# Score and logit units in pairs of an upper and a lower row half

## The chip, the cores and the metric

The kernel runs on one core of a Trainium2 chip. The metric is the device time of one execution in microseconds (us). Five engines work side by side: PE (TensorE, matrix products; its weight loads are shown apart as PEld), DVE (VectorE), ACT (ScalarE), POOL (GpSimd) and SP (SyncE, which issues most of the DMA transfers). They wait for each other by semaphores only. PE writes its results to eight banks, called `ps[:, 0..7, :]`, from which ACT and DVE read.

## The reference

One layer of a decoder trunk for 256 tokens of width 1024, in float32. RMSNorm with shift and scale from a condition vector (adaLN) gives `h`. One product `z = h @ w_in` has columns for two token mixers and two gates. The part that the change touches is the sparse attention:

```
s     = einsum('bqhd,bsd->bqhs', iq, ik)            # 8 indexer heads of width 64, one shared key
score = einsum('bqh,bqhs->bqs', iw, relu(s))        # causal; top 64 keys of each query are kept
logits = einsum('bqhd,bqkd->bqhk', q, k_sel) * 64**-0.5 + bias     # 8 attention heads of width 64
p = softmax(logits);  out = einsum('bqhk,bqkd->bqhd', p, v_sel)
```

The other mixer is a gated linear recurrence (HGRN2). Both are projected, merged by sigmoid gates, projected again and added. Then a mixture of 32 experts (4 per token, each with matrices of 1024x2048 and 1024x1024) and a last norm.

## The kernel before, in words

**Stages.** Mixer first (to about 300 us), then the experts in 16 pairs. Each pair multiplies two experts' tiles on the two column halves of PE (line 1922). Weights stream through a ring of six slots in the mixer and through six slots of double size with the experts; SP issues each transfer when its slot has been read, in the fixed order of `mixer_stream`.

**z blocks.** `w_in` is cut into 21 blocks of 256 columns. A block is 16 products (`z_block`, line 1605) of 128 rows and, but for the third block, 256 columns into one bank; ACT copies the bank out (`evac_z`, line 686), counted by the semaphore `z_ready`. Block n+1 uses the other bank, and block n waits until block n-2 is copied. Blocks 3 and 7 (counted from 0) are not multiplied at one go: `z_part` (line 1644) does some of the 16 products at a time. Four stand ahead of the units, the others between them.

**Score units** (lines 1659 to 1670). The queries' 8 heads of 64 lie two by two on the 128 rows: even units read rows 0 to 63, odd units rows 64 to 127. Unit u makes two heads' products (line 1666) into bank 2 or 3 by turns; units 0 to 3 cover 128 queries and 128 keys, units 4 to 7 the other queries and 256 keys. From unit 2 on, PE waits until ACT has read unit u-2 (`relu_ready`). ACT applies ReLU (line 713), DVE adds up the scores (line 1050). After the last unit DVE picks the top 64 (lines 1062 and 1063) and adds the selection to the bias (line 1071). PE goes on with the row sums of an adaLN section (`ada(2)`, line 1548) and blocks 4 to 6.

**Logit units** (lines 1679 to 1690) have the same form with line 1686; DVE reads them (line 1083) and adds them to the bias, counted by `logit_ready`. After the last unit DVE takes maxima (lines 1092 to 1096), does an adaLN section (lines 937 and 939), the forget gates and scans (to line 1119), the division of the attention output (line 1122), and the operands of the recurrence's levels (lines 1147 to 1159). ACT takes the exponentials (lines 732 and 736), copies blocks 8 and 9 (line 703), then copies six groups of transposed probabilities (line 744), then does the forget gate's exponential and the sigmoid (lines 748 and 750).

**PE after the logits.** Blocks 8 and 9, six groups of four transposes of the probabilities (line 1700), each from the third on behind ACT's copy of the group two before it; the attention output (line 1708), block 10, transposes of the output (line 1716), block 11, and the levels of the recurrence (lines 1731 and 1740) by pairs with a block between two pairs. Level n waits for DVE's operand (`lvl_x`).

All this order is written out by hand in each engine's program; no planner moves it.

Of the kernel before, what the change touches and what calls it, by code (L numbers as in the profile page):

```python
# [88 lines left out]
def build(nc, x, c, w_ada, b_ada, norm_mix_w, w_in, hgrn_lb_logits, hgrn_norm_w, rel_bias, w_proj_a,  # L89
# [19 lines left out]
    with ctx:  # L109
# [237 lines left out]
        def tile_src(kind, n):  # L347

            if kind == "ada":
                j0, c0 = 2 * (n % 4), D * (n // 4)  # L350
                return w_ada[0].rearrange("(p j) n -> p j n", j=KC)[:, j0:j0 + 2, c0:c0 + D]
            if kind == "in":
                _, c0, w = Z_BLOCKS[n]
                return w_in[0].rearrange("(k p) n -> p k n", p=P)[:, :, c0:c0 + 256]
            if kind in ("pa", "pb"):
                w = (w_proj_a if kind == "pa" else w_proj_b)[0]
                return w.rearrange("(k p) n -> p k n", p=P)[:, :, 512 * n:512 * n + 512]
            return w_out[0].rearrange("(k p) n -> p k n", p=P)[:, :, 256 * n:256 * n + 256]

        def tile_at(kind, n):  # L360

            s, full = place[(kind, n)]
            a, w = tile_src(kind, n).shape[1:]
            return raw(s)[:, 0:a * w].rearrange("p (a w) -> p a w", a=a), raw_full[s], full
# [67 lines left out]
        def z_bank(n):  # L432

            return 6 if n == 0 else n % 2
# [190 lines left out]
        def _(a):  # L625
# [60 lines left out]
            def evac_z(n, plain=False):  # L686
                a.wait_ge(z_mm, n + 1)
                bank = ps[:, z_bank(n), :]
                kind = Z_BLOCKS[n][0]
                if kind == "IKV":  # L690
                    rows = bank[:, T:T + 144].rearrange("p (t n) -> p t n", t=TT)
                    nc.scalar.activation(z[0:64, Z_IK, 0:T], bank[64:128, 0:T], ACT.Copy)
                    nc.scalar.activation(z[64:128, Z_IK, 0:T], bank[64:128, 0:T], ACT.Copy)
                    nc.scalar.activation(z[:, Z_IK, T:T + 16].rearrange("p (t n) -> p t n", t=TT), rows[:, :, 0:8], ACT.Copy,
                                         scale=ATT_H ** -0.5 * ATT_D ** -0.5).then_inc(ik_ready, 1)
                    nc.scalar.activation(z[0:64, Z_KV, 0:T], bank[0:64, 0:T], ACT.Copy)
                    nc.scalar.activation(z[64:128, Z_KV, 0:T], bank[0:64, 0:T], ACT.Copy)
                    nc.scalar.activation(z[:, Z_KV, T:T + 128].rearrange("p (t n) -> p t n", t=TT), rows[:, :, 8:72],
                                         ACT.Copy).then_inc(z_ready, 1)
                elif kind == "GATE" and not plain:  # L700
                    nc.scalar.activation(z[:, Z_AT[n], :], bank, ACT.Sigmoid).then_inc(z_ready, 1)
                else:
                    nc.scalar.activation(z[:, Z_AT[n], :], bank, ACT.Copy).then_inc(z_ready, 1)
# [33 lines left out]
                                             bias=small[:, 40 + hd:41 + hd],  # L737
                                             accum_out=small[:, 56 + hd:57 + hd]).then_inc(probs_ready, 1)
            evac_z(8)
            evac_z(9)  # L740
            a.wait_ge(brow_out, 16)
            for u in range(6):
                a.wait_ge(pT_mm, u + 1)
                nc.scalar.activation(pT[:, u // 2, 4 * (u % 2):4 * (u % 2) + 4, :],
                                     ps[:, 2 + u % 2, :].rearrange("p (h t) -> p h t", h=4),
                                     ACT.Copy).then_inc(pT_ready, 1)
            a.wait_ge(hg_lin, 1)
            nc.scalar.activation(lx1, lx1, ACT.Exp, scale=-1.0).then_inc(hg_exp, 1)
            a.wait_ge(z_ready, 9)
# [784 lines left out]
        def _(pe):  # L1534
# [3 lines left out]
            def ada(s):  # L1538

                pe.wait_ge(acc_ready, s + 1)  # L1540
                pe.wait_ge(mod_ready, s)
                if s in (3, 4):
                    for k in range(KC):
                        last = mm(ps[:, 4, k:k + 1], acc[:, s % 2, d_cols(k)], upper[:, 1, 0:1], start=True, stop=True)
                    last.then_inc(ada_mm, 1)
                    return
                for g in range(2):
                    last = mm(ps[:, 4 + g, :], upper[:, 1, :], acc[:, s % 2, 512 * g:512 * g + 512], start=True, stop=True)
                last.then_inc(ada_mm, 1)
# [89 lines left out]
            def z_open(n):  # L1639
                _, full, at = tile_at("in", n)  # L1640
                pe.wait_ge(full, at)
                pe.wait_ge(z_ready, n - 1)

            def z_part(n, lo, hi):
                w = tile_at("in", n)[0]
                for m in range(lo, hi):
                    j, k = m // KC, m % KC
                    last = mm(ps[:, z_bank(n), T * j:T * j + T], w[:, k, P * j:P * j + P], hT[:, k, :], start=(k == 0), stop=(k == KC - 1))  # L1648
                if hi == 2 * KC:
                    last.then_inc(z_mm, 1)  # L1650
# [8 lines left out]
            for u in range(8):  # L1659
                tt, S = u // 4, (u // 4 + 1) * P  # L1660
                if u >= 2:
                    pe.wait_ge(relu_ready, u - 1)

                r, lo = u % 4, 64 * (u % 2)
                for j in range(2):
                    last = mm(ps[:, 2 + u % 2, j * S:(j + 1) * S],
                              z[lo:lo + 64, Z_IQ + r // 2, T * j + tt * P:T * j + tt * P + P],
                              z[lo:lo + 64, Z_IK, 0:S], start=True, stop=True)
                last.then_inc(score_mm, 1)
                z_part(3, 4 + 3 * u // 2, 4 + 3 * (u + 1) // 2)  # L1670
            ada(2)
            for n in range(4, 7):
                z_block(n)
# [5 lines left out]
            for u in range(8):  # L1679
                tt, S = u // 4, (u // 4 + 1) * P  # L1680
                if u >= 2:
                    pe.wait_ge(logit_ready, u - 1)

                r, lo = u % 4, 64 * (u % 2)
                for j in range(2):
                    last = mm(ps[:, 2 + u % 2, j * S:(j + 1) * S],
                              z[lo:lo + 64, Z_QB + r // 2, T * j + tt * P:T * j + tt * P + P],
                              z[lo:lo + 64, Z_KV, 0:S], start=True, stop=True)
                last.then_inc(logit_mm, 1)
                z_part(7, 4 + 3 * u // 2, 4 + 3 * (u + 1) // 2)  # L1690
            z_block(8)
            z_block(9)

# [434 lines left out]
```

## Time and profile before

| | |
|---|---|
| runs | 1232.19, 1233.46, 1233.62 us (median 1233.46) |
| the profiled execution | 1233.96 us, its span 1232.1 us |
| PE busy | 1131.0 us, 92% of the span |
| DVE busy | 392.9 us, 32% |
| ACT busy | 194.6 us, 16% |
| DMA | 467.05 MB, 379 GB/s on average |
| mean granted clock of PE | 0.98 |

The page gives busy shares over the whole span, which join stages with different limits. The views used below are: the windows (busy time of each engine in a stretch, with the granted clock of PE in parts of full speed, and the share of the DMA engines), the chain of waits (the work that ended last, in order of time), and the timelines of single engines, in which the bracket behind a line is the idle time ahead of it and what ended it. "x4" is the number of records merged into one line: a float32 product shows as two matrix records. The ends of matrix records are modelled and overlap the next start; starts are the better measure.

### The profile page before, as it was taken

The numbers are of one execution on the slowest core, as the hardware profiler recorded it, in microseconds if no ns is written. First come the engines' busy times: TensorE is split into PE (matmuls) and PEld (weight loads), VectorE is DVE, ScalarE is ACT, GpSimd is POOL, SyncE is SP. The second block draws the span as 40 slices with busy tenths as digits, with TensorE's granted clock in tenths as the row PEclk, the third lists the DMA queues.
The fourth block names the chain that finished last, engine by engine and source line by source line (L and its number), as shares of the span: only waits on it lengthen the run. The fifth ranks groups of instructions, "written<-read, shape, count | busy, mean of one in ns | idle before, by whom it ended". The sixth has DMA issues, their size and how long they took to land.

```text
span 1232.1 us, 14388 instructions
## 1 busy us (share of the span) xinstructions
PE 1131.0 (92%) x5725; PEld 579.0 (47%) x5725; DVE 392.9 (32%) x830; ACT 194.6 (16%) x417; POOL 14.4 (1%) x27
## 2 busy tenths in 40 slices
PE   7999999999999998989798979898988989897996
PEld 5877899888334242424242433324242424242432
DVE  6466992534513030303030312212130303030424
ACT  3123523102111010102020201101010101020102
POOL 0020000000000000000000000000000000000000
PEclk9999999999999999999999999999999999999999
DMA  9993763776999999999999999999999999999995
GB/s 359 325 312 108 276 205 103 273 307 267 396 410 430 410 430 432 431 429 432 431 429 432 429 431 431 430 432 431 429 432 429 431 432 429 432 430 431 426 418 228
DMA packets 71066, 467.05 MB, mean 379 GB/s; under 512 B 8532, under 2 KB 33416, under 8 KB 45560
## 3 DMA queue, kind: packets, MB, share of 16 engines
q1 hardware_dynamic: 68384, 460.11, 90.5%
q0 software_dynamic: 1616, 6.23, 1.4%
q8 instruction: 24, 0.39, 0.1%
q10 hardware_dynamic: 1032, 0.23, 0.1%
q14 instruction: 10, 0.08, 0.0%
HBM read 463.93 MB, written 2.62 MB: 379 GB/s over the span
## 4 chain that ended last, share of the span: by engine, by line
PE 73%; DMA 24%; DVE 1%; issue 1%; SPq 1%; ACT 0%; DVEq 0%; ACTq 0%
PE ps L1922 22%; DMA raw_b<-in_w_mlp_dram 22%; PE ps L1944 17%; PE ps L1625 7%; PE ps L1902 4%; PE ps L1894 3%; PE ps L1954 3%; PE ps L1787 2%; PE ps L1636 2%; PE ps L1797 2%; DMA raw_ring<-in_w_mlp_dram 2%; PE ps L1648 1%; PE ps L1740 1%; PE ps L1621 1%; DMA raw_ring<-in_w_ada_dram 1%
## 5 line engine op out<-in xcount | busy, mean ns | idle before, releaser
L1922 PE MATMUL ps<-raw_b,xs 128*64 128x512 f32 x1216 | 335.8, 609 | 47.9 <-DMA raw_b<-in_w_mlp_dram 25.1
L1922 PE MATMUL ps<-raw_ring,xs 128*64 128x512 f32 x784 | 248.0, 629 | 29.8 <-DMA raw_ring<-in_w_mlp_dram 29.8
L1922 PEld LDWEIGHTS ps<-raw_b,xs 128*64 128x64 f32 x1216 | 109.9, 140 | 262.5 <-issue 230.9
L1944 PE MATMUL ps<-raw_ring,hidden_work 128*64 128x512 f32 x752 | 219.6, 595 | 1.3 <-DVE hidden_work L1386 0.7
L1402 DVE COPY hs_lin<-ps 128x512 f32<-128x512 f32 x16 | 11.0, 690 | 532.2 <-PE ps L1922 532.2
L1922 PEld LDWEIGHTS ps<-raw_ring,xs 128*64 128x64 f32 x784 | 75.9, 144 | 117.1 <-issue 79.3
L1944 PE MATMUL ps<-raw_b,hidden_work 128*64 128x512 f32 x272 | 113.3, 595 | 0.0
L1944 PEld LDWEIGHTS ps<-raw_ring,hidden_work 128*64 128x64 f32 x752 | 67.4, 137 | 71.7 <-issue 70.1
L1625 PE MATMUL ps<-hT,raw_ring 128*128 128x256 f32 x416 | 91.4, 379 | 0.0
L843 ACT ACTIVATE h<-ps 128x512 f32<-128x512 f32 x16 | 9.6, 597 | 479.6 <-PE ps L1922 479.6
L1625 PEld LDWEIGHTS ps<-hT,raw_ring 128*128 128x128 f32 x416 | 78.6, 190 | 10.9 <-issue 0.5
L1944 PEld LDWEIGHTS ps<-raw_b,hidden_work 128*64 128x64 f32 x272 | 33.9, 137 | 70.7 <-issue 70.2
L1902 PE MATMUL ps<-ysb,st 128*128 128x512 f32 x128 | 58.6, 596 | 0.8 <-DVE ysb L1354 0.8
L939 DVE SCALAR_TENSOR_TENSOR acc<-raw_ring,cc,acc 128x1024 f32<-128x1024 f32 x40 | 51.4, 1285 | 6.9 <-DMA raw_ring<-in_w_ada_dram 5.5
L832 ACT ACTIVATE xs<-ps,ffn_col 128x128 f32<-128x128 f32 x120 | 43.5, 468 | 30.3 <-PE ps L1894 30.3
L1365 DVE TENSOR_TENSOR hidden_work<-ps,b1T 128x256 f32<-128x256 f32 x128 | 45.2, 416 | 7.4 <-PE ps L1954 6.1
L1894 PE MATMUL ps<-pick,h_parts 128*128 128x128 bf16 x720 | 42.8, 219 | 0.0
L1894 PEld LDWEIGHTS ps<-pick,h_parts 128*128 128x128 bf16 x720 | 41.6, 98 | 1.0 <-issue 0.8
L1341 DVE TENSOR_SCALAR pick_g<-iota,route 128x64 f32<-128x64 f32 x64 | 15.7, 309 | 70.5 <-PE ps L1885 70.4
L1349 DVE TENSOR_TENSOR hT<-hT,ps 128x512 f32<-128x512 f32 x56 | 35.1, 680 | 3.0 <-PE ps L1904 2.5
L1902 PEld LDWEIGHTS ps<-ysb,st 128*128 128x128 f32 x128 | 23.0, 191 | 26.3 <-issue 24.7
L1787 PE MATMUL ps<-bias,raw_ring 128*128 128x256 f32 x128 | 28.1, 380 | 0.7 <-issue 0.7
(318 smaller groups left out, 895.3 us busy)
## 6 DMA issues: line engine op xcount, KB each, us to landing
raw_b<-in_w_mlp_dram SPq DMA_DIRECT2D x88, 2048.0 KB, 17.0
raw_ring<-in_w_mlp_dram SPq DMA_DIRECT2D x87, 2048.0 KB, 16.7
raw_ring<-in_w_ada_dram SPq DMA_DIRECT2D x24, 1024.0 KB, 8.3
raw_ring<-in_w_in_dram SPq DMA_DIRECT2D x20, 1024.0 KB, 6.9
raw_ring<-in_w_mlp_dram SPq DMA_DIRECT2D x14, 1024.0 KB, 12.1
raw_b<-in_w_mlp_dram SPq DMA_DIRECT2D x6, 1024.0 KB, 11.9
raw_ring<-in_w_out_dram SPq DMA_DIRECT2D x4, 1024.0 KB, 8.6
extra_tile<-in_w_mlp_dram SPq DMA_DIRECT2D x2, 2048.0 KB, 11.9
```

The lines of the kernel that those rows point to most:

```text
L832: last = nc.scalar.activation(xs[:, k, :], ps[:, at + bank, P * (k % 4):P * (k % 4) + P], ACT.Identity, scale=ffn_col[:, 32 + k:33 + k], b ...
L939: ins = V.scalar_tensor_tensor(out=dst, in0=w[:, jj, :], scalar=cc[:, 1, j:j + 1], in1=dst, op0=ALU.mult, op1=ALU.add)
L1349: V.tensor_tensor(dst, dst, ps[:, Y_BANKS[n], :], ALU.add).then_inc(y_added, 1)
L1365: V.tensor_tensor(dst[:, 4 * hf:4 * hf + 4, half_cols(ab)], ps[:, bank + hf, :].rearrange("p (c s) -> p c s", c=4)[:, :, half_cols(ab)], b ...
L1625: last = mm(bank[:, T * j:T * j + T], w[:, k, P * j:P * j + P], hT[:, k, :], start=(k == 0), stop=(k == KC - 1))
L1636: last = mm(bank[:, T * tt:T * tt + T], hT[:, k, tt * P:(tt + 1) * P], w[:, k, :], start=(k == 0), stop=(k == KC - 1))
L1787: last = mm(ps[:, 2 * (u % 2) + bk, T * j:T * j + T], w[:, k, lo:lo + P], src[:, k, :], start=(k == 0), stop=(k == 3))
L1894: last = mm(ps[:, bank + k // 4, P * (k % 4):P * (k % 4) + P], h_parts[:, tt, part, d_cols(k)], pick[:, tt, :], start=(tt == 0 and part == ...
L1902: last = mm(ps[:, Y_BANKS[n], :], st[:, rows], ysb[:, cols], start=True, stop=not bias)
L1922: last = mm(ps[64 * ab:64 * ab + 64, nb, :], xs[:, 2 * i + j, SLOTS * ab:SLOTS * ab + SLOTS], expert_slot(slot_of(g, i, ab))[:, 2 * FF * j ...
L1944: last = mm(ps[64 * ab:64 * ab + 64, 4 + nb, :], act[:, 4 * i + j, SLOTS * ab:SLOTS * ab + SLOTS], expert_slot(slot_of(g, W1_TILES + i, ab ...
L1954: last = tr(ps[:, bank, P * c:P * c + P], hs[:, 512 * hf + c:512 * hf + 512:4], ident[:, :])
```

## The change

Three edits; every product, copy and semaphore remains, and only the order differs.

1. In the score stage `z_part(3, ...)` no longer follows each unit with one or two products. It follows units 1, 3 and 5 with four products each. The units so stand in pairs: 0 and 1, 2 and 3, 4 and 5, 6 and 7; the first of a pair reads rows 0 to 63, the second rows 64 to 127. Behind units 6 and 7 stands no product of the block, which ends before them.
2. The same in the logit stage with `z_part(7, ...)`.
3. On ACT, `evac_z(9)` moves from ahead of the six probability copies to behind them.

```diff
@@ ACT
             evac_z(8)
-            evac_z(9)
             a.wait_ge(brow_out, 16)
             for u in range(6):
                 a.wait_ge(pT_mm, u + 1)
                 nc.scalar.activation(pT[:, u // 2, 4 * (u % 2):4 * (u % 2) + 4, :],
                                      ps[:, 2 + u % 2, :].rearrange("p (h t) -> p h t", h=4),
                                      ACT.Copy).then_inc(pT_ready, 1)
+            evac_z(9)
             a.wait_ge(hg_lin, 1)
@@ PE, score units
                 last.then_inc(score_mm, 1)
-                z_part(3, 4 + 3 * u // 2, 4 + 3 * (u + 1) // 2)
+                if u in (1, 3, 5):
+                    z_part(3, 2 * u + 2, 2 * u + 6)
@@ PE, logit units
                 last.then_inc(logit_mm, 1)
-                z_part(7, 4 + 3 * u // 2, 4 + 3 * (u + 1) // 2)
+                if u in (1, 3, 5):
+                    z_part(7, 2 * u + 2, 2 * u + 6)
```

## Rows read from the trace of the kernel before

**Rows 1.** Windows: stretch, length, busy us of each engine, granted clock, DMA share, GB/s.

```profile
120.00:165.00 45.00, 44.31 (x270) 40.19 (x269) 42.65 (x53) 22.18 (x47) 0.55 (x1) 1.00 0.71 241
420.00:1200.00 780.00, 702.25 (x3560) 276.03 (x3556) 164.11 (x374) 89.89 (x197) 0.00 (x0) 0.97 1.01 430
```

**Rows 2.** Chain that ended last, in order of time: start us, us, what.

```profile
54.45 3.45 PE ps L1628 x16
...
78.47 20.72 PE ps L1625 x96
...
174.30 3.57 PE ps L1740 x32
...
418.50 18.51 DMA raw_b<-in_w_mlp_dram
```

**Rows 3.** Timeline of PE in the score stage: start us, us, what, [idle before].

```profile
63.14 0.71 PE L1666 MATMUL ps<-z 64*128 64x128 f32 x4
63.77 0.70 PE L1648 MATMUL ps<-hT,raw_ring 128*128 128x256 f32 x2
...
70.13 0.70 PE L1648 MATMUL ps<-hT,raw_ring 128*128 128x256 f32 x2
70.76 1.13 PE L1666 MATMUL ps<-z 64*128 64x256 f32 x4
...
76.59 1.88 PE L1548 MATMUL ps<-acc,upper 128*128 128x512 f32 x4
```

**Rows 4.** Timeline of PE among the expert products of one pair.

```profile
421.07 0.59 PE L1922 MATMUL ps<-raw_b,xs 128*64 128x512 f32 x1
421.08 0.59 PE L1922 MATMUL ps<-raw_ring,xs 128*64 128x512 f32 x1
421.50 0.59 PE L1922 MATMUL ps<-raw_b,xs 128*64 128x512 f32 x1
...
427.37 8.78 PE L1922 MATMUL ps<-raw_ring,xs 128*64 128x512 f32 x32 [2.69 <-DMA raw_ring<-in_w_mlp_dram]
437.15 3.22 PE L1922 MATMUL ps<-raw_b,xs 128*64 128x512 f32 x14 [0.99 <-DMA raw_b<-in_w_mlp_dram]
```

**Rows 5.** Timeline of PE from the logit stage to the levels.

```profile
100.84 0.71 PE L1686 MATMUL ps<-z 64*128 64x128 f32 x4
...
113.33 1.13 PE L1648 MATMUL ps<-hT,raw_ring 128*128 128x256 f32 x4
...
128.11 1.04 PE L1700 MATMUL ps<-ident,bias 128*128 128x128 f32 x8
...
154.73 1.95 PE L1740 MATMUL ps<-level_x 128*128 128x128 f32 x16
```

**Rows 6.** Timeline of DVE in the same stretch.

```profile
101.67 0.43 DVE L1083 SCALAR_TENSOR_TENSOR bias<-ps,bias 128x256 f32<-128x256 f32 x1 [4.10 <-PE ps L1686]
...
113.50 0.88 DVE L1083 SCALAR_TENSOR_TENSOR bias<-ps,bias 128x256 f32<-128x256 f32 x2 [0.80 <-PE ps L1686]
...
153.88 0.69 DVE L1159 TENSOR_TENSOR level_x<-z 128x512 f32<-128x512 f32 x1
```

**Rows 7.** Timeline of ACT in the same stretch.

```profile
125.43 0.57 ACT L703 ACTIVATE z<-ps 128x512 f32<-128x512 f32 x1
...
128.80 1.09 ACT L744 ACTIVATE pT<-ps 128x512 f32<-128x512 f32 x2
...
134.96 1.06 ACT L750 ACTIVATE level_x<-z 128x1024 f32<-128x1024 f32 x1
```

**Rows 8.** Timeline of DVE in the levels.

```profile
164.59 0.69 DVE L1159 TENSOR_TENSOR level_x<-z 128x512 f32<-128x512 f32 x1
...
176.19 1.50 DVE L1168 COPY_PREDICATED aT<-masks,ps 128x512 f32<-128x512 uint8 x2 [0.56 <-PE ps L1740]
```

**Rows 9.** Window of PE alone: length, busy us, granted clock, DMA share, GB/s.

```profile
428.00:429.00 1.00, 1.00 (x6) 0.50 0.99 426
```

**Rows 10.** DMA issue of 61.87 us: engine, count, KB, us to landing.

```profile
raw_ring<-in_w_in_dram SPq DMA_DIRECT2D x1, 1024.0 KB, 15.0
```

## The prediction

> **What bounds the kernel now.** I read the windows by stage first, then the chain of waits, then each engine's timeline around the change. The windows show two regimes. From 420 to 1200 us the DMA share is 1.01 and PE fills 702 of 780 us; from 120 to 165 us PE fills 44.31 of 45 us and the DMA engines are only 0.71 busy [rows 1]. The chain agrees: PE pieces through the mixer, and from 418.50 us on long pieces of the expert weights' transfer, the first of 18.51 us [rows 2]. The expert transfers start when PE gives tiles free, so the transfer-bound end keeps its length and starts when the mixer lets it: what the mixer's path gains arrives at the end whole, if the path gains it at every crossing of engines. So I work out where the path runs between the score stage (63 us) and the last levels (176 us).
>
> **The two stages on PE.** 16 records of a 128x256 product take 3.45 us, 0.2156 each, and a block product is two records, 0.431 us; 32 records of 128x128 take 3.57 us, 0.1116 each [rows 2]. A unit is four records: 0.446 us in the four units of 128 keys, 0.862 us in the four of 256. But from the first unit of 128 to the next block product 0.63 us pass (63.14 to 63.77), and from the one product at 70.13 to the unit at 70.76 also 0.63, where 0.431 would do [rows 3]. Each change between 64-row units and 128-row products costs something on its own. From the first unit at 63.14 to the row sums at 76.59 are 13.45 us [rows 3]. Work in it: 12 products x 0.431 + 4 x 0.446 + 4 x 0.862 = 10.40 us; the rest, 3.05 us, over 15 changes is 0.203 us each. The logit stage has the same form: 100.84 to the products after the last unit at 113.33 is 12.49 us [rows 5].
>
> Before, a stage has 16 changes (in and out of each unit); in pairs it has 8. That removes 8 x 0.203 = 1.62 us a stage. The number of products and units is the same.
>
> Next, the two units of a pair. The lower one uses rows 0 to 63, the upper one 64 to 127, and they write different banks. No row shows two row halves side by side. The nearest rows are the expert products on the two column halves: the product of the one half starts at 421.07 and of the other at 421.08, and the next on the first half only at 421.50 [rows 4]. So neighbours in the queue on different halves run together, and two on the same half do not. In a pair the order is four lower records, then four upper ones: only the last lower and the first upper are neighbours on different halves. I take one record saved a pair: 2 x 0.1116 + 2 x 0.2156 = 0.65 us a stage. From below the bound is no overlap and one more change at each of the 4 switches (-0.81 us); from above the whole shorter half of each pair, 2 x 0.446 + 2 x 0.862 = 2.62 us. PE's gain is then 1.62 + 0.65 = 2.27 us a stage, 4.55 us in both.
>
> The Trainium skill ("TensorEngine Tiling (Array Packing)", Key Properties) says that changing the tiling mode drains the array, but not changing the tile within a mode; this trace's 0.203 us at each change agrees with the first half. The page's table of theoretical speedup gives up to 2x for contractions of 64 or less; taken whole, it would be the upper bound above and the last rival below.
>
> **What waits for the pairs.** The third unit of a stage needs the first one's bank read. Between pairs stand 4 products and two changes, 1.72 + 0.41 = 2.13 us. The reader of a wide logit unit is DVE, 0.88 us, starting 0.17 us after the unit [rows 5, 6]; 1.05 us are hidden under 2.13 plus the second unit. Cost nothing; without the cover it would be about 1 us a pair. Weights aren't late: the tile issued at 61.87 lands 15.0 us later, at 76.9 [rows 10]; its block is the second of the three that start at 78.47 [rows 2], 6.9 us on, at 85.4.
>
> **Where the gain is cut: DVE behind the logits.** DVE starts its last logit operation at 113.50, as PE ends the last unit, and then has no idle that another engine ends until the operand of the second level, done at 153.88 + 0.69 = 154.57 [rows 6]: maxima, adaLN sums, scans, levels. PE's second level starts at 154.73 [rows 5], 0.16 us after it: the two meet with no slack, and DVE is 42.65 of 45 us busy [rows 1]. The fourth level's operand is done at 164.59 + 0.69 = 165.28 [rows 8]; only at 176.19 does DVE wait for PE again. So what counts is when the last logit unit ends, not when PE leaves the stage, and all the block products now stand ahead of that unit. Before, 15 changes and 10 of the interleaved products precede its end; after, 7 and 12. It comes 8 x 0.203 - 2 x 0.431 + 0.65 = 1.41 us earlier within its stage. But units 7 and 8 now end only 0.65 us apart (three records), and DVE needs 0.88 for the first: 0.23 us are lost. The stage gives DVE 1.18 us.
>
> The score stage gives its 2.27 us in full: DVE waited 4.10 us for the first logit unit [rows 6], and its own score work moves forward too. The path gains 2.27 + 1.18 = 3.45 us, and PE's other 1.1 us become a wait at the second level.
>
> **The moved copy.** z block 9 is copied out after the six probability copies instead of before them. Its room: the first probability copy starts at 128.80, when the first four transposes, begun at 128.11, end at about 128.7 [rows 5, 7]; up to 0.1 us for PE, which waits for DVE later: nothing. ACT's exponentials and block 8's copy end at 125.43 + 0.57 = 126.00 [rows 7]; moved by 3.45 that is 122.55, and PE comes to the transposes at 128.11 - 4.55 = 123.56, still covered by about 1 us. Behind the moved copy stand the forget-gate exponential and the sigmoid, which ended at 134.96 + 1.06 = 136.02 [rows 7]; DVE uses them some 7 us later. If that cover were gone it would cost the copy's 0.6 us.
>
> **Sum.** The profiled execution took 1233.96 us; less 3.45 it is 1230.5. The median of the runs shown, 1233.46, lies 0.5 lower: 1230.0 us, 0.28% faster. About 0.2%, 2.47 us, is what a measurement can tell from no change.
>
> **Rivals.**
> A. The halves don't overlap. For: no row shows it for rows. Against: the column halves do. The first stage gives 1.62, the second 1.62 - 0.86 - 0.02 = 0.74: 2.36 us, 1231.1 us.
> B, the other side. Switching from lower to upper half costs as much as a change. With price c, each of the 8 switches costs c on both terms: gain 2.36 - 8c. At 0.203 it is 0.7 us (1232.7); from 0.295 us on the kernel is slower; at two changes, 0.41, it loses 0.9 (1234.4). For: every other switch of row use in the stage costs 0.203. Against: the column halves switch at 0.01 us [rows 4].
> C. DVE does not hold the path (PE's start at the second level being fixed by PE alone): 4.55 us, 1228.9 us. Against: the 0.16 us above.
> D. PE's new wait at the second level lets its clock fall. After a wait of 2.69 us at 427.37 [rows 4] the granted clock was 0.50, 1.2 GHz, in the slice from 428 [rows 9]; after one of 0.99 at 437.15 [rows 4] the products ran on at full pace. Three microseconds at half clock cost about 1.6: 1231.6 us. My 1.1 us is near the harmless one.
> E. Both halves run side by side throughout: the score stage 1.62 + 2.62, the logit stage 1.62 - 0.86 + 2.62 less a full DVE operation, 0.88: 6.74 us in all, 1226.7 us. Against: the order of the queue, and rows 4's equal halves being 0.43 apart.
>
> **How the numbers follow.** Forecast 0.63, A 0.12, B 0.09, C 0.06, D 0.06, E 0.04. The range must reach A, C and D and most of B's first value: 1228.6 to 1232.7. Runs differ by about 0.7 us either way, so the forecast counts as over 0.2% in nearly 0.9 of its cases, A in a third, B not: faster 0.66, within 0.29, slower 0.05.
>
> **What would show it.** After: pairs as one piece of eight 64-row records with a change before and after only, the first upper record starting with the last lower one; row sums at about 74.3 us instead of 76.59; the first logit unit at 98.6; DVE's operand of the second level done at 151.1; before PE's second level an idle of about 1.1 us ended by DVE, at full clock. A last logit unit that does not end 3.7 us earlier would break the sum; so would a wait inside the pairs, or an expert stage that is not simply moved.

## The result and the profile after

The changed kernel takes 1225.89 us (median of 5 runs, 1225.75 to 1228.59), the one before 1233.46: ratio 0.9944, 95% interval 0.9931 to 0.9957, 7.6 us faster. Forecast were 1230.0 us and a range from 1228.6; the gain is more than twice the forecast one. The time lies below the range, nearest to rival E (1226.7). The profiled execution took 1225.75 us, its span 1223.8.

The windows that answer to [rows 1]; columns as there:

```profile
120.00:165.00 45.00, 43.28 (x267) 39.38 (x268) 42.49 (x58) 17.55 (x22) 0.56 (x1) 1.00 0.70 241
420.00:1200.00 780.00, 703.56 (x3566) 277.24 (x3564) 169.98 (x386) 90.05 (x197) 0.00 (x0) 0.97 1.01 430
```

The two regimes stay as they were: the expert stretch is as full of transfers as before (share 1.01, 430 GB/s), and in the stretch from 120 us, which holds somewhat later work now, PE is 1.0 us less busy. The chain's first long transfer answers to the last of [rows 2]:

```profile
410.55 18.64 DMA raw_b<-in_w_mlp_dram
```

It starts 7.95 us earlier than before (418.50), which is nearly the whole difference of the spans, 8.3 us. So the mixer's gain does arrive at the end, and it is made ahead of 410 us. Where, the timeline of PE shows, for [rows 3]:

```profile
61.66 0.72 PE L1666 MATMUL ps<-z 64*128 64x128 f32 x8
62.31 1.99 PE L1648 MATMUL ps<-hT,raw_ring 128*128 128x256 f32 x8
...
66.81 1.14 PE L1666 MATMUL ps<-z 64*128 64x256 f32 x8
67.89 1.99 PE L1648 MATMUL ps<-hT,raw_ring 128*128 128x256 f32 x8
...
70.88 1.98 PE L1548 MATMUL ps<-acc,upper 128*128 128x512 f32 x4
```

Eight records of 64 rows take from 61.66 to the next start at 62.31, 0.65 us; before, four took 0.63. The eight wide ones take 1.08 us; before, four took 1.06, from this line to the product at 70.13 in [rows 3]:

```profile
69.07 1.13 PE L1666 MATMUL ps<-z 64*128 64x256 f32 x4
```

The second unit of each pair costs next to nothing, 0.02 us. The same timeline, cut to the stretch from 61.6 to 61.7 us, holds two records of the pair that have started by then:

```profile
61.66 0.39 PE L1666 MATMUL ps<-z 64*128 64x128 f32 x2
```

In e4 below, where all eight records are of one half, the second starts 0.21 us behind the first. So here the first upper record starts with the first lower one, though three lower records stand between them in the queue.

From the first unit to the row sums are now 9.22 us instead of 13.45: 4.23 us less. PE from the logit stage on, for [rows 5]:

```profile
95.24 0.72 PE L1687 MATMUL ps<-z 64*128 64x128 f32 x8
...
104.54 7.17 PE L1625 MATMUL ps<-hT,raw_ring 128*128 128x256 f32 x32
...
118.46 1.04 PE L1702 MATMUL ps<-ident,bias 128*128 128x128 f32 x8
...
146.68 2.05 PE L1742 MATMUL ps<-level_x 128*128 128x128 f32 x16 [1.43 <-DVE level_x L1159]
```

The predicted wait of PE ahead of the second level is there, 1.43 us (forecast: 1.1). DVE in the same stretch and in the levels, for [rows 6, 8]:

```profile
96.06 0.89 DVE L1083 SCALAR_TENSOR_TENSOR bias<-ps,bias 128x256 f32<-128x256 f32 x2 [2.21 <-PE ps L1687]
...
104.62 1.80 DVE L1083 SCALAR_TENSOR_TENSOR bias<-ps,bias 128x256 f32<-128x256 f32 x4 [1.19 <-PE ps L1687]
...
145.93 0.69 DVE L1159 TENSOR_TENSOR level_x<-z 128x512 f32<-128x512 f32 x1
...
168.24 1.50 DVE L1168 COPY_PREDICATED aT<-masks,ps 128x512 f32<-128x512 uint8 x2 [0.56 <-PE ps L1742]
```

DVE now reads the last two units in one piece of 1.80 us, as both end together, and waits for no other engine up to the second level's operand. And ACT, for [rows 7]:

```profile
117.47 0.58 ACT L703 ACTIVATE z<-ps 128x512 f32<-128x512 f32 x1
119.15 1.09 ACT L743 ACTIVATE pT<-ps 128x512 f32<-128x512 f32 x2 [1.10 <-PE ps L1702]
...
122.95 0.59 ACT L703 ACTIVATE z<-ps 128x512 f32<-128x512 f32 x1
...
126.53 1.06 ACT L750 ACTIVATE level_x<-z 128x1024 f32<-128x1024 f32 x1
```

ACT ends block 8's copy at 117.47 + 0.58 = 118.05 and waits 1.10 us for the end of the first transposes, which PE starts at 118.46. The exponentials still have their cover, but 0.41 us of it, where about 1 us was forecast. The copy of block 9 now stands at 122.95.

### The profile page after: what moved, and what is told of

Read it like the earlier page. It is cut to its first block, busy times and chain, and to the rows that moved or that the text cites. A ratio compares the mean times of both kernels' runs of the same rounds, so it can differ in the third digit from the quotient of the medians.

```text
span 1223.8 us, 14388 instructions
## 1 busy us (share of the span) xinstructions
PE 1119.2 (91%) x5725; PEld 573.3 (47%) x5725; DVE 392.8 (32%) x830; ACT 194.4 (16%) x417; POOL 14.5 (1%) x27
## 3 DMA queue, kind: packets, MB, share of 16 engines
HBM read 463.93 MB, written 2.62 MB: 381 GB/s over the span
## 4 chain that ended last, share of the span: by engine, by line
PE 69%; DMA 25%; DVE 4%; issue 1%; SPq 1%; ACT 0%; DVEq 0%; ACTq 0%
PE ps L1924 22%; DMA raw_b<-in_w_mlp_dram 22%; PE ps L1946 17%; PE ps L1625 7%; PE ps L1904 4%; PE ps L1896 3%; PE ps L1956 3%; PE ps L1789 2%; PE ps L1799 2%; DMA raw_ring<-in_w_ada_dram 2%; DMA raw_ring<-in_w_mlp_dram 2%; PE ps L1648 1%; PE ps L1742 1%; DVE acc L939 1%; PE ps L1621 1%
```

## The experiments

Two distances compare traces whatever the start of the execution: A from the first product of block 3 to the row sums (score stage), B from the row sums to the first product of the recurrence's output at line 1759 of the kernel before (logit stage and levels). All are worked out from starts in PE's timelines.

| kernel | A, us | B, us | median, us | before in the same comparison | ratio, 95% interval |
|---|---|---|---|---|---|
| before | 15.32 | 127.67 | | | |
| changed | 11.09 | 125.43 | 1225.89 | 1233.46 | 0.9944 (0.9931 to 0.9957) |
| e1 score stage only | 11.14 | 127.79 | 1229.68 | 1233.58 | 0.9970 (0.9958 to 0.9982) |
| e2 logit stage only | 15.32 | 125.30 | 1231.35 | 1233.58 | 0.9983 (0.9974 to 0.9993) |
| e3 copy only | 15.32 | 127.67 | 1233.93 | 1233.58 | 1.0004 (0.9994 to 1.0014) |
| e4 pairs of one half | 13.65 | 127.23 | 1231.31 | 1233.58 | 0.9984 (0.9975 to 0.9993) |
| e5 changed, again | 11.09 | 125.41 | 1227.03 | 1233.78 | 0.9940 (0.9925 to 0.9954) |
| e6 both halves in each unit | 12.81 | 125.12 | 1228.13 | 1233.78 | 0.9953 (0.9939 to 0.9967) |
| e7 last unit earlier | 11.08 | 123.74 | 1224.55 | 1233.78 | 0.9918 (0.9900 to 0.9935) |
| e8 block 12 first | 12.83 | 123.56 | 1224.61 | 1233.78 | 0.9918 (0.9901 to 0.9936) |
| e9 e7 and e8 | 11.09 | 123.61 | 1225.26 | 1233.47 | 0.9931 (0.9918 to 0.9944) |
| e10 fours | 10.47 | 122.86 | 1224.16 | 1233.47 | 0.9921 (0.9908 to 0.9934) |
| e11 fours, two and two | 11.78 | 124.17 | 1226.55 | 1233.47 | 0.9946 (0.9932 to 0.9959) |
| e12 e8 again | 11.08 | 123.56 | 1224.98 | 1233.47 | 0.9933 (0.9920 to 0.9946) |

In e8's profiled execution the first four products of block 3 took 3.6 us instead of 1.9, at a granted clock of 0.50 (1.2 GHz) from 60.5 to 63.8 us; that is its A, and e12 shows the kernel without it.

After the result three theories stood: (1) the halves of a pair run side by side for their whole length, and DVE cuts the logit stage's part; (2) the forecast's single record; (3) the pairs save their changes only, and the rest is the start of the execution.

**e1 to e3: the three edits alone.** The edits are the three of the change, one at a time.

> Pairs in the score stage alone; logit stage and copy as before. Theory 1, the two halves of a pair run side by side for their whole length: PE leaves the stage 8 x 0.203 + 2.62 = 4.24 us earlier and nothing takes it back, 1229.2 us from 1233.46. Theory 2, one record of overlap a pair (the forecast): 2.27 us, 1231.2. Theory 3, the pairs save the changes only and the rest of the 7.6 us came from the start of the execution: 1.62 us, 1231.8.

Measured: 3.9 us faster, A 4.18 us shorter; B is 0.12 us longer, about 0.1 of it in the row sums behind the last unit. Theory 1.

> Pairs in the logit stage alone. Theory 1: PE leaves the stage 4.24 us earlier, but DVE's last logit operation only 1.62 - 0.86 + 2.62 - 0.88 = 2.5 us, and DVE sets the path: 1231.0 us, with a PE wait of about 1.5 us ahead of the second level. If PE set the path: 1229.2. Theory 2: 1.18 us, 1232.3.

Measured: 2.2 us faster, B 2.37 us shorter, and PE's wait for the level operand is 1.41 us. Theory 1 with DVE on the path: PE leaves the stage about 4 us earlier and keeps 2.4.

> Only the copy of block 9 moved behind the six probability copies. Both theories: no change, within 0.1 us (1233.4). A rival in which the copy holds the transposes' path: up to 0.6 us faster.

Measured: no change (1.0004, interval across 1); A and B are those of before to the hundredth. The transposes' wait for ACT stays too:

```profile
129.51 1.12 PE L1700 MATMUL ps<-ident,bias 128*128 128x128 f32 x8 [0.40 <-ACT pT L743]
```

It is a loop between ACT's copies and PE's transposes, and the copy of block 9 was not in it. Nor, by the sums, does it matter in the changed kernel: e1 and e2, which leave it where it was, together shorten A by 4.18 and B by 2.25 us, the changed kernel 4.23 and 2.24.

**e4: pairs without two halves.** The order of the heads changes on PE and, alike, on DVE, in both stages; shown is the edit on PE:

```diff
-                r, lo = u % 4, 64 * (u % 2)
+                r = (0, 2, 1, 3)[u % 4]
+                lo = 64 * (r % 2)
```

> The changed kernel, but each pair takes two units of the same row half (heads' order permuted on PE and DVE alike); changes and products between pairs are as in the changed kernel, no two halves stand side by side. Theory 1: the overlap's 2.62 us a stage go: score stage 1.62, logit stage 1.62 - 0.86 - 0.02 = 0.74, 2.4 us faster than before, 1231.1. Theory 3 (changes alone count): as fast as the changed kernel, 1225.9. Theory 2: 1231.1 as well, against 1230.0 for the changed kernel.

Measured: 2.3 us faster than before (forecast 2.4). Theory 3 is out, since all changes between row modes are saved here as in the changed kernel, which gains three times as much. PE's timeline:

```profile
63.00 1.16 PE L1669 MATMUL ps<-z 64*128 64x128 f32 x8
64.08 1.99 PE L1650 MATMUL ps<-hT,raw_ring 128*128 128x256 f32 x8
...
69.02 1.99 PE L1669 MATMUL ps<-z 64*128 64x256 f32 x8
70.94 1.99 PE L1650 MATMUL ps<-hT,raw_ring 128*128 128x256 f32 x8
```

The same eight records take 1.08 us instead of 0.65, and 1.92 instead of 1.08, when they share a half: the difference is four records, 4 x 0.108 and 4 x 0.21.

**e5: the changed kernel again.**

> The changed kernel itself, measured again beside the others of this call. Theory 1 by the trace's own terms: 4.24 + 2.5 = 6.7 us faster than before, 1226.9 from 1233.58. If the first comparison's 7.6 us hold, 1226.0.

Measured: 6.75 us faster, as the terms say. A and B together are 6.5 us shorter in both traces of the changed kernel. The 7.6 of the first comparison has some of the executions' own spread in it, of which more below.

**e6: both halves in each unit, no pairs.** The order of units and products is that of before; each unit takes one lower and one upper head. Shown are the score units; the logit units change alike, and ACT and DVE read the two banks in one operation:

```diff
-                r, lo = u % 4, 64 * (u % 2)
+                r = u % 4
                 for j in range(2):
-                    last = mm(ps[:, 2 + u % 2, j * S:(j + 1) * S],
-                              z[lo:lo + 64, Z_IQ + r // 2, T * j + tt * P:T * j + tt * P + P],
-                              z[lo:lo + 64, Z_IK, 0:S], start=True, stop=True)
+                    at = T * (r % 2) + tt * P
+                    last = mm(ps[:, 2 + 4 * (u % 2) + j, 0:S],
+                              z[64 * j:64 * j + 64, Z_IQ + r // 2, at:at + P],
+                              z[64 * j:64 * j + 64, Z_IK, 0:S], start=True, stop=True)
```

> The kernel before with its order of units and products, but each unit takes one head of the lower and one of the upper row half, into two banks (2 and 3, 6 and 7 by turns; ACT and DVE read the two banks in one operation). So the halves stand side by side without any change between units and products being saved. Theory 1: each unit takes half its time, 4 x 0.223 + 4 x 0.431 = 2.62 us less in each stage, also for DVE in the logit stage, as the products still stand where they stood: 5.2 us faster than before, 1228.3. Theory 2 (overlap of neighbours only, one record a unit): 4 x 0.112 + 4 x 0.216 = 1.31 us a stage, 2.6 us in all, 1231.0. If the pairs' gain needs the saved changes: 1233.6.

Measured: 5.65 us faster, A 2.51 and B 2.55 us shorter; 2.62 was expected for each. PE's timeline:

```profile
61.99 0.49 PE L1668 MATMUL ps<-z 64*128 64x128 f32 x4
62.41 0.70 PE L1649 MATMUL ps<-hT,raw_ring 128*128 128x256 f32 x2
...
67.05 0.70 PE L1668 MATMUL ps<-z 64*128 64x256 f32 x4
67.69 0.70 PE L1649 MATMUL ps<-hT,raw_ring 128*128 128x256 f32 x2
...
148.45 1.96 PE L1743 MATMUL ps<-level_x 128*128 128x128 f32 x16
```

A narrow unit takes 0.42 us from start to start instead of 0.63, a wide one 0.64 instead of 1.06: half of its work, the change unaltered. There is no wait ahead of the second level, since PE and DVE gain the same in the logit stage.

**e7 and e8: is PE's new wait a loss?** Two ways to take it away:

```diff
-                if u in (1, 3, 5):
-                    z_part(7, 2 * u + 2, 2 * u + 6)
+                if u % 2 == 1:
+                    z_part(7, *{1: (4, 6), 3: (6, 8), 5: (8, 12), 7: (12, 16)}[u])
```

> The changed kernel with the last four products of block 7 behind the last logit unit: 2, 2 and 4 products between the pairs, 4 after them, one more change on PE. Theory 1 with DVE on the path: the last logit unit ends 4 x 0.431 = 1.72 us earlier, PE's wait of 1.43 us ahead of the second level goes and PE becomes the bound: 1.2 us faster than the changed kernel, 1225.6. If PE sets the path anyway: 0.2 us slower than the changed kernel, for the change added.

```diff
-                if n % 2 == 1:
+                if n % 2 == 0 and n < 8:
                     z_block(12 + n // 2)
```

> The changed kernel with each of blocks 12 to 15 one level earlier on PE (behind levels 0, 2, 4 and 6 instead of 1, 3, 5 and 7), so that block 12 covers PE's wait ahead of the second level. If that wait is a loss on the path, as theory 1 has it: up to 1.4 us faster than the changed kernel, 1225.4. If DVE itself sets the time through the levels: no change.

Measured: both 2.4 to 2.5 us below the changed kernel of the same comparison (e5), with four runs each, where 1.2 and up to 1.4 were expected; B is shorter by 1.67 and 1.85 us. The 95% intervals of e7 and e8 overlap e5's by a little, and e12 is 2.05 us below e5 in another comparison; B is the surer measure. It gains more than the idle time of 1.43 us, since from start to start the wait is 1.60: from the first level (144.19) to the second (146.68) 2.49 us pass in the changed kernel, and 0.89 in e7. In e8 the next two levels also take 3.57 us instead of 3.81. PE's second level in e7 starts without a wait:

```profile
146.82 1.95 PE L1742 MATMUL ps<-level_x 128*128 128x128 f32 x16
```

and in e8 block 12 stands in the wait's place, with no idle in the next two levels:

```profile
146.57 1.05 PE L1733 MATMUL ps<-level_x 128*128 128x128 f32 x8
147.46 7.07 PE L1636 MATMUL ps<-raw_ring,hT 128*128 128x256 f32 x32
154.37 3.73 PE L1742 MATMUL ps<-level_x 128*128 128x128 f32 x32
```

So the wait was a loss on the path, and the place of the last logit unit did set it.

**e9: both.** The two edits above together.

> The changed kernel with both of the last two edits: last four products behind the last logit unit, and blocks 12 to 15 one level earlier. Each took away the same PE wait, so together they give no more than one: within 0.4 us of either (1224.6). If they add up, DVE being the bound on a longer stretch: another 1.5 us, 1223.

Measured: 1225.26 us, B 123.61 as in e8 and e12: they take away the same wait and don't add up.

**e10 and e11: fours, and the reach of the overlap.** e10 on top of e8. Shown are the score units on PE; the logit units change alike, with four products of block 7 between the fours and eight behind them, and ACT and DVE read the same four banks:

```diff
-                if u >= 2:
-                    pe.wait_ge(relu_ready, u - 1)
+                if u >= 4:
+                    pe.wait_ge(relu_ready, u - 3)
...
-                    last = mm(ps[:, 2 + u % 2, j * S:(j + 1) * S],
+                    last = mm(ps[:, (2, 3, 6, 7)[u % 4], j * S:(j + 1) * S],
...
-                if u in (1, 3, 5):
-                    z_part(3, 2 * u + 2, 2 * u + 6)
+                if u == 3:
+                    z_part(3, 4, 16)
```

> Units in fours on four banks (2, 3, 6, 7): one run of four units of 128 keys and one of four of 256 keys a stage, all 12 products of block 3 between them; in the logit stage 4 products between and 8 after; blocks 12 to 15 one level earlier. 4 changes a stage instead of 8: 4 x 0.203 = 0.8 us a stage on PE, 1.6 us below the kernel with block 12 moved alone (1224.6): 1223.0. If DVE or ACT can't empty four banks in the cover of the products: no gain or slower.

e11 is e10 with e4's order of heads, so that a four is lower, lower, upper, upper.

> As the fours, but in each the two lower units stand first and the two upper ones behind (eight lower records, then eight upper). If PE takes an upper record ahead of all eight lower ones that stand in front of it: the same time as the fours. If its reach ends at the four records that the pairs showed: each four takes 12 records' time instead of 8, 4 x 0.112 + 4 x 0.216 = 1.3 us a stage more, 2.6 us slower than the fours.

> The changed kernel with blocks 12 to 15 one level earlier, again, as the measure for the three others: 1224.6 us, 9.2 us below before.

Measured: e10 1224.16 us, 0.8 us below e12 (A 0.61 and B 0.70 us shorter, 1.31 together; 1.6 was expected): the fastest of all, though its interval overlaps those of e8 and e12. e11 is 2.4 us slower than e10 (2.6 expected). PE in e10:

```profile
63.46 1.26 PE L1666 MATMUL ps<-z 64*128 64x128 f32 x16
64.65 5.45 PE L1648 MATMUL ps<-hT,raw_ring 128*128 128x256 f32 x24
70.03 2.10 PE L1666 MATMUL ps<-z 64*128 64x256 f32 x16
72.06 1.98 PE L1548 MATMUL ps<-acc,upper 128*128 128x512 f32 x4
```

PE in e11:

```profile
63.36 1.71 PE L1669 MATMUL ps<-z 64*128 64x128 f32 x16
65.00 5.45 PE L1650 MATMUL ps<-hT,raw_ring 128*128 128x256 f32 x24
70.37 2.96 PE L1669 MATMUL ps<-z 64*128 64x256 f32 x16
73.27 1.98 PE L1550 MATMUL ps<-acc,upper 128*128 128x512 f32 x4
```

Sixteen narrow records take 1.19 us in e10 and 1.64 in e11; the wide ones 2.03 and 2.90. The differences, 0.45 and 0.87, are four records each time. So behind eight lower records an upper one does not start with the first of them; of the time of eight upper records half is hidden. The starts show where the overlap begins. e11's timeline of PE up to 63.90 us, and up to 63.95:

```profile
63.36 0.71 PE L1669 MATMUL ps<-z 64*128 64x128 f32 x4
```

```profile
63.36 0.93 PE L1669 MATMUL ps<-z 64*128 64x128 f32 x6
```

Four records start one by one in the first 0.54 us, then two within 0.05 us: the first upper record comes with the fifth lower one, when three lower records are left ahead of it. Whether the limit counts records, units or their weight loads is open.

## Why the prediction was wrong, step by step

- **One record saved a pair** is the step that failed, a term mis-sized by four: I put 0.65 us a stage, and the score stage gave 4.23 - 1.62 = 2.61, the upper bound that I had written beside it (2.62). I read the starts of the column halves at 421.07, 421.08 and 421.50 [rows 4] as "only neighbours run together". But there the halves alternate, so both are full all the time, and the next record of the same half could not start earlier under any rule. The rows fitted both readings and I chose the narrow one, giving the other 4 in 100. e4 and e6 show the overlap by itself; e11 shows where it ends.
- **The changes at 0.203 us** held: e4, which has only these, gains 1.67 us in A (1.62 forecast). Its second part came out lower: B gains 0.44 us, 0.74 was forecast. Of the difference about 0.1 us lies in the row sums behind the last unit, from whose start to the next block 1.83 us pass instead of 1.71; the rest is open.
- **DVE behind the logits** held. The path keeps 2.24 us of the logit stage's gain (B), PE waits for the rest at the second level, and e7 and e8 win it back. With the pair's term right, the same sum gives 2.50 us for this stage and 6.74 in all; both traces of the changed kernel show 6.5 in A and B, and the second measurement 6.75.
- **What waits for the pairs**: nothing did. No unit in the changed kernel's trace waits for ACT or DVE, and the weights were in time.
- **The moved copy** costs and gives nothing (e3). The forecast cover of about 1 us measured 0.41: PE gained 1.70 us on ACT there (9.65 against 7.95 from trace to trace), and 1.10 was forecast. It still suffices.
- **The expert stage is moved, not altered**: of 8.2 us between the two profiled executions 7.95 are there at 410.55 us.
- **Rivals.** A: e4 is A made real, 1231.3 against 1231.1. B fell: e1's pairs pay nothing for the switch. C fell: the wait is there. D fell: the granted clock is 1.00 in the window that holds the 1.43 us. That so short a wait is harmless does not hold everywhere, though: in e8's profiled execution PE waited 0.94 us for a transfer up to 60.42 us, and the clock was 0.50 (1.2 GHz) from 60.5 to 63.8 us; the products there took 1.74 us longer. What sets the two cases apart is open. E was right in mechanism for the pairs, though not for any order of the halves (e11), and near in price: 6.74 us against 6.5 in A and B.

The Trainium skill ("TensorEngine Tiling (Array Packing)", Theoretical Speedup) gives up to 2x for a contraction of 64 or less. The runs agree with the whole of it where the halves stand within the reach: 0.446 + 0.446 us of narrow records take 0.65 - 0.20 = 0.45 us.

## What to carry to other kernels

Put products on different row halves close together, alternating within a few records: here the second half then cost 0.02 us, and the order of heads or blocks is usually ours to choose. Group them, too, so that PE changes between row uses less often. When a stage is reordered, follow the last result that the slower engine behind it waits for: products that used to stand behind it may now stand ahead, and what PE gains there is only a wait.

## What the runs showed of the hardware

An upper record starts ahead of three lower ones that stand in front of it (the changed kernel, 61.66 us), and of no more than three in e11 (63.9 us); rows of before could not tell this. And executions of the same early code differ by about 1.5 us before the score stage begins. In the kernel before, block 3 began at 61.27 us; in the changed one at 59.79, with nothing changed ahead of it. PE's timeline of before has

```profile
20.90 2.90 PE L1579 MATMUL ps<-pT 32*128 32x384 f32 x4
23.73 3.57 PE L1565 MATMUL ps<-upper,acc 128*128 128x1 f32 x16
```

and that of the changed kernel

```profile
20.68 1.53 PE L1579 MATMUL ps<-pT 32*128 32x384 f32 x4
22.14 2.08 PE L1565 MATMUL ps<-upper,acc 128*128 128x1 f32 x16
```

The records take about half the time. The granted clock shows as 0.69 in the changed kernel and 1.00 in the one before from 20 to 30 us, and as 0.50 and 1.00 from 30 to 40 us, though the records of before are the slower ones. Its 1.00 can't be right there: the 32 records of line 1560 take 6.96 us in both kernels, and the changed one runs them at 0.50, 1.2 GHz. The trace of before has its first entry of the clock at 42.0 us, and a stretch without an entry shows as 1.00. So the changed kernel's execution had the higher level, 2.4 GHz, from 20.4 to 23.8 us, as its trace has it, and before's records of that stretch went at the lower one. The traces of e1, e2, e5, e6 and e8 have the shorter start as well, those of e3, e4, e7, e9, e10, e11 and e12 the longer one.

Of the 8.2 us between the two profiled executions 1.48 are of this and not of the change: they are luck of the execution. The mean granted clock tells the two starts apart, being at most 0.975 in every trace with the shorter start and at least 0.977 in those with the longer one. All five executions behind the 1225.89 us have 0.972 to 0.974. Of the 30 executions of the kernel before beside e1 to e4, 19 are of the first kind, with a median of 1232.64 us, and 11 of the second, with 1234.19. So part of the 7.6 us can be of the start, and the 6.5 us in A and B are the surer measure of the change. The starts are not all of the spread: in e3 and e4 the two kinds differ by less than 0.2 us. What lets the clock rise early in some executions wasn't tried.
